# Reordering the scores, the gathers and the filling units of the second block's attention in a two-block decoder kernel on one core

## The diff under test

In the plan, the first two blocks of scores of each pair now follow the product with the values of the pair before, and are followed by the other two as a pair. The next pair's qss and qrope, and the query product after it, come after the gather. The string of digits is new: between the last scores of a pair and its product with the values stand the next query product, two gates and two branch products (for c = 2: two gates and two branch products, with the first scores of the next pair between them). SyncE keeps a count of weights asked for, and asks, before it waits for a gather's blocks, for one weight tile more than the order of the units had asked for by then.

```diff
@@ -32,7 +32,7 @@
-        "00033007353335333353363333335333333533633533333633333353363333353633333336333"
+        "00033007353335333333333363355333333333333363355333333333333653365333333333366"
@@ -511,11 +511,11 @@
         for c in range(4):
             nxt = qc(c + 1) if c < 3 else []
             if not c:
-                main += [Unit("sc", "b", l, 0, 0, s=True), *nxt[:1], Unit("sc", "b", l, 0, 1, s=True)]
-            main += [Unit("blocks", l, c, 0), *nxt[1:], Unit("sc", "b", l, c, 2, s=True), Unit("blocks", l, c, 1),
-                     Unit("sc", "b", l, c, 3, s=True), Unit("blocks", l, c, 2), Unit("blocks", l, c, 3), Unit("gather", l, c)]
+                main += [Unit("sc", "b", l, 0, 0, s=True), nxt[0], Unit("sc", "b", l, 0, 1, s=True)]
+            main += [Unit("blocks", l, c, 0), Unit("blocks", l, c, 1), Unit("sc", "b", l, c, 2, s=True), Unit("sc", "b", l, c, 3, s=True),
+                     Unit("blocks", l, c, 2), Unit("blocks", l, c, 3), Unit("gather", l, c), *nxt[1:]]
             if c < 3:
-                main += [Unit("sc", "b", l, c + 1, 0, s=True), *qc(c + 2)[:1 if c < 2 else 0], Unit("sc", "b", l, c + 1, 1, s=True)]
+                main += [*qc(c + 2)[:1 if c < 2 else 0], Unit("sc", "b", l, c + 1, 0, s=True), Unit("sc", "b", l, c + 1, 1, s=True)]
             values = [Unit("pbc", l, c, pj=True), Unit("pv", "b", l, c, o=True), Unit("bsplit", l, c)]
             main += values if c < 3 else []
@@ in sync @@
+            asked = [0]
+
             def next_raw(i):
-                if i >= NW:
-                    return
+                while asked[0] <= min(i, NW - 1):
+                    ask_raw(asked[0])
+                    asked[0] += 1
+
+            def ask_raw(i):
                 arr, off, n, cols = place[weights[i]]
                 if i >= NRAW:
                     w.wait_ge(*rest_ready(i - NRAW))
...
                 if c == 3:
+                    asked[0] = 1
                     next_raw(1)
...
-            for u in plan:
+            for n_unit, u in enumerate(plan):
...
                 elif k == "gather":
                     l, c = a
+                    next_raw(coming[n_unit] + NRAW)
                     if c:
                         w.wait_ge(mm_done, ("pv", "b", l, c - 1))
...
+        coming = [u.w0 for u in plan]
```

## What the kernel has to compute

```python
for i in range(DEPTH):                       # 2 layers
    hn = rmsnorm(h, ln_mix[i])
    (aq, ak, av, hy, gq, gk, gv, go, glr, gates) = split_cols(hn @ w_in[i], IN_SPLITS_2)
    y_a = attention_mixer(aq, ak, av, ...) @ w_br_attn[i]    # 8 query heads, 2 key heads, 64 wide
    y_b = hyena_mixer(hy, ...) @ w_br_hyena[i]
    y_c = gla_mixer(gq, gk, gv, go, glr, ...) @ w_br_gla[i]
    gate = jax.nn.sigmoid(gates.reshape(B, L, N_BRANCH, D_MODEL))
    mixed = gate[:, :, 0] * y_a + gate[:, :, 1] * y_b + gate[:, :, 2] * y_c
    h = h + mixed @ w_out[i]
    ...

# attention_mixer, for each block of 128 queries:
    s = jnp.einsum("bkgqd,bktd->bkgqt", qblk, k).astype(F32) * scale
    p = jax.nn.softmax(s, axis=-1).astype(v.dtype)
    return jnp.einsum("bkgqt,bktd->bkgqd", p, v)
```

## The kernel as it stood

| | before |
|---|---|
| median of 3 runs | 3299.21 us |
| the profiled execution | 3298.15 us |
| its span | 3296.4 us |
| TensorE busy | 3239.1 us, 98% |
| VectorE, ScalarE, GpSimd busy | 1609.1, 1289.5, 1571.3 us |
| mean granted TensorE clock | 0.994 |
| chain that ended last, TensorE's share | 89% |
| the same, line of the gather's issues (L2724) | 2% |
| gather transfers (PTB<-BLK) | 64, of 256 KB, 4.7 us to landing |

### Profiler output for the unedited kernel

How to read it: one execution, slowest core, us unless ns; L and a number is a source line. 1 busy time by engine, 2 the same in 40 slices (tenths; PEclk the granted TensorE clock), 3 DMA queues, 4 the chain that set the end, 5 groups by cost and what they waited for, 6 DMA issues and landing times.

```text
span 3296.4 us, 40031 instructions
## 1 busy us (share of the span) xinstructions
PE 3239.1 (98%) x15156; PEld 2549.6 (77%) x15156; DVE 1609.1 (49%) x2736; ACT 1289.5 (39%) x1986; POOL 1571.3 (48%) x1224
## 2 busy tenths in 40 slices
PE   9999999999999999989999999999998999999999
PEld 7788778787778767658788888887665778888887
DVE  4566433537543679654555321227875556442020
ACT  4333643333463322444446322223244544543231
POOL 4554344545334553224463565646332445546473
PEclk9999999999999999999999999999999999999999
DMA  4323224323323523452352433333244335334332
GB/s 157 98 85 92 83 84 151 110 87 93 100 74 96 180 78 125 112 138 87 115 177 94 136 118 97 105 122 124 89 121 130 96 102 184 115 126 127 96 91 96
DMA packets 136760, 370.15 MB, mean 112 GB/s; under 512 B 17646, under 2 KB 18222, under 8 KB 136568
## 3 DMA queue, kind: packets, MB, share of 16 engines
q1 hardware_dynamic: 136568, 367.60, 36.4%
HBM read 316.02 MB, written 25.30 MB: 104 GB/s over the span
## 4 chain that ended last, share of the span: by engine, by line
PE 89%; DVE 5%; SPq 2%; DMA 2%; ACT 1%; issue 1%; POOL 0%; DVEq 0%; ACTq 0%
PE B L935 26%; PE B L937 26%; PE B L936 26%; SPq L2724 2%; PE B L1000 1%; PE B L1126 1%; DMA PTB<-BLK 1%; PE B L1104 1%; PE B L1159 1%; PE B L1201 1%; PE B L1209 1%; PE B L1190 1%; DVE BLK L2124 1%; PE B L1075 1%; PE B L1066 1%
## 5 line engine op out<-in xcount | busy, mean ns | idle before, releaser
L1724 POOL TENSOR_TENSOR WSP<-WRAW,WSP 128x512 fp32r<-128x512 f32 x1036 | 1359.4, 1333 | 1515.2 <-ACT WSP L1342 1514.5
L935 PE MATMUL B<-H,WSP 128*128 128x512 f32 x2496 | 993.8, 398 | 5.1 <-POOL WSP L1724 5.1
L937 PE MATMUL B<-H,WSP 128*128 128x512 f32 x2496 | 972.5, 390 | 0.0
L936 PE MATMUL B<-H,WSP 128*128 128x512 f32 x2496 | 971.8, 389 | 0.0
L1342 ACT ACTIVATE WSP<-WRAW 128x1024 fp32r<-128x1024 f32 (+1 forms) x567 | 555.9, 984 | 708.5 <-PE B L937 522.5
L935 PEld LDWEIGHTS B<-H,WSP 128*128 128x128 f32 x2496 | 468.6, 188 | 134.1 <-issue 24.7
L936 PEld LDWEIGHTS B<-H,WSP 128*128 128x128 f32 x2496 | 468.9, 188 | 100.6 <-issue 6.9
L937 PEld LDWEIGHTS B<-H,WSP 128*128 128x128 f32 x2496 | 468.6, 188 | 99.4
L1807 DVE TENSOR_TENSOR B<-B,RN 128x512 f32<-128x512 f32 x194 | 134.9, 697 | 400.1 <-PE B L937 383.9
L935 PE MATMUL B<-YM,WSP 128*128 128x512 f32 x512 | 199.4, 389 | 0.0
L937 PE MATMUL B<-YM,WSP 128*128 128x512 f32 x512 | 199.2, 389 | 0.0
(11 more groups left out here) (451 smaller groups left out, 4813.9 us busy)
## 6 DMA issues: line engine op xcount, KB each, us to landing
WRAW<-in_wb SPq DMA_DIRECT2D x318, 512.0 KB, 3.7
WRAW<-in_wa SPq DMA_DIRECT2D x153, 512.0 KB, 3.7
PTB<-BLK SPq DMA_DIRECT2D x64, 256.0 KB, 4.7
WRAW<-in_wa SPq DMA_DIRECT2D x50, 256.0 KB, 2.6
WRAW<-in_wb SPq DMA_DIRECT2D x48, 256.0 KB, 2.7
parked<-HYT SPq DMA_DIRECT2D x24, 256.0 KB, 2.1
QA<-RXA SPq DMA_DIRECT2D x64, 64.0 KB, 2.0
xs<-PA SPq DMA_DIRECT2D x16, 256.0 KB, 4.4
```

What stands on the lines that cost most here:

```text
L935: e.matmul(o, L[0], R[0], start=first, stop=False)
L936: e.matmul(o, L[0], R[1], start=False, stop=False)
L937: return e.matmul(o, L[1], R[0], start=False, stop=last)
L1724: x = e.tensor_tensor(WSP[:, i % NSP, 1, c:c + CUT], WRAW[:, i % NRAW, c:c + CUT], WSP[:, i % NSP, 0, c:c + CUT].bitcast(fp32), ALU.subtract)
```

## On the chip

Run time stayed within half a per cent, down by 0.26%.

| | before | after |
|---|---|---|
| median | 3298.78 us (20 runs, 3293.94 to 3303.93) | 3289.81 us (20 runs, 3285.82 to 3296.53) |
| ratio, 95% interval | | 0.9974 (0.9967 to 0.9981) |
| span of the profiled execution | 3296.4 us | 3289.9 us |
| TensorE busy | 3239.1 us | 3239.9 us |
| TensorE idle (span less busy) | 57.3 us | 50.0 us |

The kernel became 9.0 us (0.27%) faster, half of the 17.8 us forecast from 3298.8 us, and 3289.8 us lies inside the stated range. The two profiled executions differ by 6.5 us, and between them TensorE's idle time fell by 7.3 us; the executions of one kernel scatter by about 10 us, so sums of single waits explain the 6.5 us and not the last 2.5 us of the medians.

The account below looks back on a forecast made before the run. TensorE was taken to bound the kernel: 3299 us less 17 us of gather waits, less 3 us for faster products with the values, plus 2 us for later weight tiles, gives 3281 us, range 3269 to 3297 us.

Parts of the forecast that it names:

- TensorE bounds the kernel, and the waits for the gather can be filled: Before the product with the values: eight waits of 28.9 us, to be covered by about 21 us of TensorE work against 16.
- some 12 us of waits stay in the gather and the rotation: In attention, about 1 us stays for c = 0 and 1, 3.5 us for c = 2; some 6 us each layer.
- a gain of 17 us: Waits for gathered blocks, both layers: of the 28.9 us, 12 us stay and 17 us are gained.
- The stretch from the last scores to the gather: From the last scores to the first gather transfer: 5.9 us, plus about 3.5 us for two transposes and a maximum.
- later weight tiles take 2 us back: Products with weights behind the gather: tiles arriving later cost 2 us of the gain.
- strongest way to the other side: Gather and exchange hold SyncE some 14 us, weight waits (6.7 us) outgrow the gain: about 3308 us; chance of slower 0.10.
- faster products with the values give 3 us: Products with the values behind long waits, 5.28 us rather than 3.65 us, speed up without the wait: 3 us gained.

## Afterwards

### Why the prediction was right in its mechanism and wrong in its size

The forecast was 3281 us; 3289.8 us was measured, 9.0 us less than before and not 17.8 us less.

**The main cause of the measured outcome.** The new order does take away the wait for the gathered blocks: 28.9 us before, 0.2 us after. Nearly half of that, 12.8 us, is given back because the weight tiles behind a gather are asked for too late. The gather's eight issues (8.7 us) and the eight small transfers of the next query's rotation, the exchange (6.3 us), hold SyncE for 15.1 us, and the four requests behind them come at 1375.13 us of the trace, when TensorE has only 4.0 us of other work left. The hold was there before the change too (15.7 us); but the new order puts four products with weights between a gather and its product with the values where the old one had two, so the tiles asked for before the hold are used up when it ends. That costs the waits on split weights (6.7 us before, 19.5 us after), and more behind them: ScalarE stands 7.4 us before the first of these tiles, so a copy that VectorE needs to scale the product with the values comes 5.0 us behind that product, and VectorE's chain to the next rotated query starts late with it. With nothing changed in the new kernel but that two of the requests are issued before the exchange, it took 3278.2 us against 3298.0 us for the kernel before on that chip (ratio 0.9941, 0.9926 to 0.9956, where the new kernel's own is 0.9974, 0.9967 to 0.9981), with 4.4 us of waits on weights.

The Trainium skill, "Perfetto Trace Analysis", in the section "Tensor Engine Instruction (MATMUL, LD_WEIGHTS)", says that ScalarE, VectorE and GpSimd take their work as a strict FIFO. This trace agrees for ScalarE: the copy's own source was ready by 1372.6 us, and it ran at 1381.25 us, behind two splits that waited for their tiles.

Step by step:

- **Right: TensorE bounds the kernel, and the waits for the gather can be filled.** All eight of 28.9 us went, but for 0.2 us.
- **Right in its number, and in part by luck: some 12 us of waits stay in the gather and the rotation.** The sum had about 1 us for each of the first two pairs and 3.5 us for the third in each layer, where the next scores wait for the rotation. Measured were 0.2 us for the gather in all and 11.0 us for the rotation, with 4.7 and 4.5 us as the third pairs'. This term was forecast as a gain of 17 us and was one of 17.7 us. But the forecast supposed weights that come nearly in time. In the run where two requests went before the exchange they did (4.4 us of waits on them), and there gather and rotation cost 0.4 and 17.6 us, 18 us and not 12, so the pauses for late weights seem to have hidden some of it. The stretch from the last scores to the gather, put at 9.4 us (5.9 and 3.5), took 14.5 us in the new kernel, as VectorE's chain started behind the late copy.
- **Wrong, and the step that failed: "later weight tiles take 2 us back".** They took 12.8 us (6.7 to 19.5 us). The prediction had the mechanism as its strongest way to the other side, with SyncE held for 14 us, but gave it a price in the sum that no row carried. The rows of the kernel after give the price: 3.9 us from the request at the end of the 15 us to ScalarE's split, 1.1 us for that split and some 2.5 us for that of GpSimd, 7.5 us in all, against the 4.0 us that TensorE has left from there. That makes a wait of about 3.5 us; the trace shows 3.65 and 3.95 us in the first layer, 3.3 and 3.7 us in the second.
- **Wrong: "faster products with the values give 3 us".** They did get faster, and by more: four of the eight had taken 5.3 to 5.7 us behind waits of 4.2 us and more, and all take 3.65 us now, 7.1 us less together. But the low level of the clock went to other products. Behind each of the six new pauses of 3.3 to 4.7 us matmuls ran at 1.2 GHz for a while, those of the projections with starts 0.43 us apart before they came back to 0.23 us, and the scores in 3.8 us for 2.0 us. TensorE's busy time went from 3239.1 to 3239.9 us, so nothing was won. With two requests put before the exchange it was 3231.5 us.
- **Not in the sum:** other waits fell by 2.4 us.

Together: 28.7 us won, 12.8 and 11.0 us given back, 2.4 us of others, which makes the 7.3 us by which TensorE's idle time fell (28.7 - 12.8 - 11.0 + 2.4).

**How much each part is worth.** The tile ahead of a gather is no gain in itself: in the old order it left the kernel at 3296.2 against 3298.0 us. Without it the new order is slower than the old one, 3327.5 against 3296.5 us. Two tiles asked for ahead of a gather gave 3285.8 against 3296.5 us, a ratio of 0.9968 that can't be told from the change's own 0.9974: the waits on weights go down to 3.6 us, but the tile after next is still late, ScalarE still stands before it for 6.5 us, and the waits for the rotation rise to 23.8 us. In the fastest kernel, with two requests before the exchange, the profiled execution was 16.2 us shorter than the new kernel's: 7.8 us of idle time and 8.4 us of busy time, with the clock low behind three pauses in place of six. So waits price only part of such a change, though one execution of each can't say how the 8.4 us divide between the clock behind pauses and the scatter of the runs. What stays open is how much of its 17.6 us of rotation waits would go if the rotation stood before the last transposes; that wasn't tried.

### What to carry to other kernels

When a long run of transfers is issued by an engine that also asks for weights, count how long it is held (here 15.1 us for sixteen issues), and compare it with the work that its first consumer has in hand from that point. A change of order can use up this reserve even where the hold stays as it was. Put the requests with the shortest reserve between the runs of transfers, not behind them. Look for what an in-order engine has behind a wait for such a tile: the lost time may be on another engine's chain, and then a cure for the first wait only renames it. Filling one gap is worth the gap less the nearest second limit, so price that second limit by rows, also where it looks like a small side term.

### What the runs showed of the hardware that was not expected

- One weight tile asked for behind a gather and not ahead of it, at four gathers in each of two layers, moved the kernel from 9.0 us faster than the kernel before to 31.1 us slower (each against the kernel before on its own chip), more than all the waits for the gather, 28.9 us, had cost.
- After a pause of 3.65 us in the kernel after, ahead of which stood 6.5 us of products with weights of 128x64 and 64x128 or with 2 columns, twelve matmuls started 0.43 us apart before the distance fell to 0.23 us: some 2.4 us lost beside the pause (twelve times 0.20 us). Such a low stretch hit the products with the values in the kernel before, and the projections and some of the scores in the kernel after. Not every pause of this length had one behind it: with two requests before the exchange, a pause of 3.38 us was followed by scores at full speed (1.99 us), and one of 2.96 us by slow ones (3.38 us). The Trainium skill, "TensorE: Matmul & The Clock Gate", Part 1, names two levels for the clock, 1.2 and 2.4 GHz; the distances of 0.43 and 0.23 us, near a factor of two, agree.
- The issue of a 256 KB gather transfer took SyncE 1.1 us on average (8.7 us for eight), that of an exchange transfer mostly 0.59 us, and that of a weight request 0.33 us in the median over the kernel, single ones near the gathers 0.43 to 0.61 us.
